# Reordering tile 1's way into the expert lookup, the attention's scaling, and the mix of two gather streams in a one-core decoder step

**Profiler page.** The page is one execution under the profiler, slowest core; times in us unless marked ns, Lnnn a source line. Parts: engine busy times, 40 slices in busy tenths (PEclk is TensorE's granted clock), DMA queues, the critical chain, the costliest instruction groups (busy, mean ns, idle before and its releaser), DMA issues.

```text
span 2068.8 us, 16416 instructions
## 1 busy us (share of the span) xinstructions
PE 1489.2 (72%) x5226; PEld 523.3 (25%) x5226; DVE 1126.1 (54%) x3155; ACT 196.4 (9%) x532; POOL 1041.2 (50%) x1119
## 2 busy tenths in 40 slices
PE   6879976578888666664666677666666666677997
PEld 4475643344323322210111111111111111111221
DVE  2266867876002677777755565575666667422000
ACT  2411114234001000000100000010000000100000
POOL 3032432233343646655666666665555555666664
PEclk9789987789899878879999999999888898999999
DMA  9586868899575989887989999998888888999997
GB/s 321 192 324 216 284 249 335 323 370 379 184 274 186 360 328 358 344 324 297 353 336 355 358 377 363 348 347 336 329 319 310 313 314 301 364 371 366 382 370 292
DMA packets 208055, 664.74 MB, mean 321 GB/s; under 512 B 19521, under 2 KB 49457, under 8 KB 207841
## 3 DMA queue, kind: packets, MB, share of 16 engines
q0 software_dynamic: 157728, 571.78, 73.5%
q1 hardware_dynamic: 50240, 91.92, 12.4%
HBM read 658.02 MB, written 5.60 MB: 321 GB/s over the span
## 4 chain that ended last, share of the span: by engine, by line
PE 27%; DVE 21%; DMA 15%; another core or an unknown queue 14%; issue 11%; POOL 10%; ACT 2%; DVEq 0%; SPq 0%; ACTq 0%; POOLq 0%
PE bank L724 11%; POOL area_r L1520 10%; DVE area_r L1370 7%; DMA area_r<-in_u_tab,eid 7%; DMA area_r<-in_v_tab,eidT 6%; PE bank L513 5%; PE bank L633 3%; PE bank L671 2%; DMA area_w<-in_v_cache 1%; DMA area_w<-in_w_in 1%; PE bank L456 1%; PE bank L594 1%; DVE area_w L1298 1%; DVE area_w L1294 1%
## 5 line engine op out<-in xcount | busy, mean ns | idle before, releaser
L724 PE MATMUL bank<-area_r,area_c 128*32 128x512 f32 (+1 forms) x1632 | 738.8, 656 | 284.0 <-DMA area_r<-in_v_tab,eidT 254.6
L1370 DVE CUSTOM_DVE_ANT_0 area_r<-area_r,bank 128x1024 f32<-128x1024 f32 x544 | 648.6, 1216 | 335.3 <-DMA area_r<-in_u_tab,eid 294.7
L1520 POOL DMA_INDIRECT area_r<-in_u_tab,eid x544 | 514.8, 946 | 619.5 <-DVE hid L1370 385.6
L1520 POOL DMA_INDIRECT area_r<-in_v_tab,eidT x544 | 510.9, 939 | 392.2 <-PE bank L724 207.3
L724 PE MATMUL bank<-area_r,area_v 128*32 128x512 f32 (+1 forms) x544 | 291.0, 665 | 112.5 <-DMA area_r<-in_v_tab,eidT 102.9
L724 PEld LDWEIGHTS bank<-area_r,area_c 128*32 128x32 f32 (+1 forms) x1632 | 143.8, 115 | 840.3 <-DMA area_r<-in_v_tab,eidT 506.2
L513 PE MATMUL bank<-area_w,area_t 128*128 128x384 f32 (+1 forms) x448 | 161.0, 516 | 19.6 <-issue 14.1
L671 PE MATMUL bank<-area_t,area_w 128*128 128x128 f32 (+1 forms) x512 | 129.5, 417 | 10.3 <-ACT area_x L824 7.8
L724 PEld LDWEIGHTS bank<-area_r,area_v 128*32 128x32 f32 (+1 forms) x544 | 52.0, 116 | 281.6 <-DMA area_r<-in_v_tab,eidT 178.9
L513 PEld LDWEIGHTS bank<-area_w,area_t 128*128 128x128 f32 x448 | 85.9, 196 | 85.3 <-issue 34.4
L671 PEld LDWEIGHTS bank<-area_t,area_w 128*128 128x128 f32 x512 | 84.2, 209 | 58.8 <-issue 57.2
(11 more groups left out here) (167 smaller groups left out, 996.1 us busy)
## 6 DMA issues: line engine op xcount, KB each, us to landing
area_w<-in_w_in SPq DMA_DIRECT2D x12, 1536.0 KB, 10.3
area_w<-in_w_q SPq DMA_DIRECT2D x16, 1024.0 KB, 8.1
area_w<-in_k_cache SPq DMA_DIRECT2D x8, 1920.0 KB, 21.1
area_w<-in_v_cache SPq DMA_DIRECT2D x8, 1920.0 KB
area_r<-in_u_tab,eid POOLq DMA_INDIRECT x544
area_r<-in_v_tab,eidT POOLq DMA_INDIRECT x544
area_w<-in_w_out SPq DMA_DIRECT2D x4, 2048.0 KB, 7.8
area_w<-in_w_in SPq DMA_DIRECT2D x2, 2048.0 KB, 15.4
```

The lines of the kernel that those rows point to most:

```text
L724: mm = pe.matmul(acc[CG * g:CG * g + m, e, :], wd[g][:, c * CG:c * CG + m], v_ring[s][:, e * 512:(e + 1) * 512], start=False, stop=False, ...
L1370: vec.tensor_tensor_reduce(out=u_ring[s], in0=u_ring[s], in1=x_cur, scale=1.0, scalar=0.0, op0=ALU.mult, op1=ALU.add, accum_out=hid[t % 2] ...
L1520: nc.gpsimd.indirect_dma_start(out=ring[s], out_offset=None, in_=table, in_offset=bass.IndirectOffsetOnAxis(ap=where, axis=0)).then_inc(la ...
```

**Timings so far.**

| | before |
|---|---|
| median of 3 runs | 2058.46 us |
| the profiled execution's own time | 2070.56 us |
| its span | 2068.8 us |
| granted TensorE clock, mean | 0.905 |
| PE busy | 1489.2 us (72%) |
| DVE busy | 1126.1 us (54%) |
| POOL busy | 1041.2 us (50%) |
| ACT busy | 196.4 us (9%) |
| moved by DMA | 664.74 MB, mean 321 GB/s |
| share of it by the gathers' queue | 571.78 MB |

**Reference program.**

```python
# attention: 12 heads of 64; p = exp(s - max), den = sum(p), o = (p @ v) / den
x = x + concat([gmlp(h), attention(h)]) @ w_out          # 1024 x 1024
xn = rmsnorm(x) * ffn_norm
q = (xn @ w_q).reshape(T, 8, 2, 128)                     # 8 heads, 2 halves
s = einsum("thcd,hcnd->thcn", q, sub_keys)               # 128 keys for each half
s1, i1 = top_k(s[:, :, 0], 16); s2, i2 = top_k(s[:, :, 1], 16)
cand = s1[..., :, None] + s2[..., None, :]               # 256 candidates a head
top_s, pos = top_k(cand, 16)
eid = take_along_axis(i1[..., None] * 128 + i2[..., None, :], pos)
g = softmax(top_s)
hid = gelu(einsum("thkd,td->thk", u_tab[eid], xn))       # table one, 16384 x 1024
x = x + einsum("thk,thkd->td", g * hid, v_tab[eid])      # table two, 16384 x 1024
y = rmsnorm(x) * final_norm
```

**Change tried.** It has four parts.

- Tile 1's output projection is followed at once by its normalisation and by the queries, key scores and routing of its first three heads (`EARLY = 3`); the other tiles' projections come after, with 4 `weigh` beside each half in place of 9. Heads 0 to 2 are then done for tiles 2 to 4, heads 3 to 7 for tiles 1 to 4. The residual of tiles 1 to 3 is added on TensorE and copied by ScalarE, not added by VectorE. The ring of query weights has three places, not two.
- In the attention of tiles 1 to 3 VectorE no longer multiplies the probabilities by 1/den; ScalarE makes a diagonal matrix of 1/den, and TensorE's transposition becomes a matmul with it. The sample's outputs are scaled, staged and stored by ScalarE.
- `route` does both halves' comparison, product and sum in one instruction each, and multiplies by 128 and adds in one: 12 linked steps, not 13. Its places among the steps change, as do those of some small operations (`copy_eidT`, `finish_y`, the order of ScalarE's work for each tile).
- GpSimd issues 32 gathers of table two (not 64) before the next of table one, and then 3 of table one for 2 of table two until table one's end; before it was 2 to 1 at first, then 1 to 1, then 1 to 2. What is left of table two follows.

```diff
--- before.py
+++ after.py
@@ -53,7 +53,7 @@
 
 
 GROUPS = P // NSAMP
-LINKS = 13
+LINKS = 12
 STEPS = [HEADS] * (NT - 1) + [HEADS // GROUPS]
 FIRST = [sum(STEPS[:t]) for t in range(NT)]
 NSTEP = sum(STEPS)
@@ -61,13 +61,14 @@
 DOTS_FIRST, DOTS_PROJ = 12, 68
 ROUTE_PROJ = {4: 2, 11: 3, 18: 4}
 ROUTE_ATT = {2: 5, 7: 6, 12: 7}
-ROUTE_STEP = ({g: [g + 1] for g in range(8, 16)} | {16: [17, 18]} | {g: [g + 2] for g in range(17, 24)}
+ROUTE_STEP = ({g: [g + 2] for g in range(8, 14)} | {15: [16], 16: [17, 18]} | {g: [g + 2] for g in range(17, 24)}
               | {g: [2 * g - 22, 2 * g - 21] for g in range(24, 31)})
 TOPS_ATT = 16
-V_LEAD = 64
-V_BESIDE = 9
-V_PER_HEAD = 8
-EID_AT = 92
+V_LEAD = 32
+V_BESIDE = 4
+V_PER_JOB = 12
+EARLY = 3
+EID_AT = {52: 2, 110: 3}
 
 
 def build(nc, x_p, x_s, k_cache, v_cache, gains, w_in, ln_gb, w_sT, b_sT, w_out, w_q, keysT, u_tab, v_tab,
@@ -318,6 +326,27 @@
 
         def dots_by_group(i):
             return DOTS_PROJ + (SLOTS - DOTS_PROJ) * (i - NG0 + 1) // N_ITER
+
+
+        JOBS = ([(h, [0]) for h in range(HEADS)] + [(h, [1]) for h in range(EARLY)]
+                + [(h, list(range(2, NT))) for h in range(EARLY)] + [(h, list(range(1, NT))) for h in range(EARLY, HEADS)])
+        SCORED = [(t, h) for h, ts in JOBS for t in ts]
+        score_at = {th: i for i, th in enumerate(SCORED)}
+        LAST_JOB = {h: max(i for i, job in enumerate(JOBS) if job[0] == h) for h in range(HEADS)}
+        EARLY_END = HEADS + EARLY
+
+        def job_tokens(i):
+            ts = JOBS[i][1]
+            return TILES[ts[0]][0], sum(TILES[t][1] for t in ts)
+
+        def scores_through(i):
+            return sum(len(ts) for _, ts in JOBS[:i + 1])
+
+        def s_of(t, h):
+            n = TILES[t][1]
+            if t == 0:
+                return s_first[0:n, h, :]
+            return s_early[0:n, h, :] if t == 1 and h < EARLY else s_rest[0:n, t - 1, h, :]
 
         def wait_apart(engine, what, value):
             engine.wait_ge(what, value)
@@ -552,13 +582,19 @@
 
             def turn_probs(u):
                 r, n = span(ATT[u])
-                pe.wait_ge(normed, u + 1)
+                if ATT[u][0] != "s":
+                    pe.wait_ge(normed, NORMED[u])
+                else:
+                    pe.wait_ge(exped, u + 1)
                 if u >= 2:
                     pe.wait_ge(pT_ready, u - 1)
                 for j, a in enumerate(range(0, n, P)):
                     w = min(P, n - a)
-                    if ATT[u][0] != "s":
+                    if u < NU0:
                         mm = turn(half(4 + u % 2)[0:w, j * r:(j + 1) * r], score_of(u)[0:r, a:a + w], r)
+                    elif ATT[u][0] != "s":
+                        mm = pe.matmul(half(4 + u % 2)[:, j * r:(j + 1) * r], score_of(u)[:, a:a + w], diag[u % SR],
+                                       start=True, stop=True)
                     else:
                         rows = ident[0:r, 0:r].rearrange("p (g w) -> p g w", w=CG)[:, :, 0:GROWS]
                         out = half(4 + u % 2)[0:w, j * SROWS:(j + 1) * SROWS].rearrange("p (g w) -> p g w", w=GROWS)
@@ -628,20 +664,31 @@
                         return w_o_half[k // (KD // 2)][:, k % (KD // 2), lo:hi]
                     return w_o_cols[c][:, k, lo - c * 512:hi - c * 512]
 
-                if t < SAMP:
-                    for k in range(KD):
+                for k in range(KD):
+                    if t < SAMP:
                         mm = pe.matmul(ps[0:n, :], featT[:, k, a:a + n], w(k, c * 512, (c + 1) * 512),
-                                       start=(k == 0), stop=(k == KD - 1))
-                else:
-                    for k in range(KD):
+                                       start=(k == 0), stop=(t == 0 and k == KD - 1))
+                    else:
                         for g, (lo, hi) in enumerate(OUT_COLS):
                             pe.matmul(ps[CG * g:CG * g + n, 0:hi - lo], featT[:, k, a:a + n],
                                       w(k, c * 512 + lo, c * 512 + hi), start=(k == 0), stop=False)
+                    if tokens and k in (2, 5):
+                        weigh_first(tokens // 3)
+                if t > 0:
                     pe.wait_ge(x_in[t], 32)
-                    for g, (lo, hi) in enumerate(OUT_COLS):
+                    for g, (lo, hi) in enumerate(OUT_COLS if t == SAMP else ((0, 512),)):
                         mm = pe.matmul(ps[CG * g:CG * g + n, 0:hi - lo], ident[0:n, 0:n],
                                        x_tile[t][0:n, c * 512 + lo:c * 512 + hi], start=False, stop=True)
                 mm.then_inc(out_done, 1)
+                if tokens:
+                    weigh_first(tokens - tokens // 3 * 2)
+
+            made = [0]
+
+            def weigh_first(n):
+                for j in range(made[0], made[0] + n):
+                    weigh(0, j)
+                made[0] += n
 
             def turn_xn(t):
                 n = TILES[t][1]
@@ -781,32 +829,37 @@
             turn_eid(0)
             pe.wait_ge(w_out_again[0], 16)
             project_out(1, 0)
+            turn_weights(0)
             pe.wait_ge(w_out_again[1], 16)
             project_out(1, 1)
-            turn_weights(0)
+            pe.wait_ge(eidT_ready, 1)
             start_sum(0)
-            made = [0]
-
-            def weigh_first(n):
-                for j in range(made[0], made[0] + n):
-                    weigh(0, j)
-                made[0] += n
-
-            pe.wait_ge(eidT_ready, 1)
+            weigh_first(V_BESIDE)
+            turn_xn(1)
+            pe.wait_ge(xnT_ready, 4)
+            pe.wait_ge(x2_ready, 4)
+            for i in range(HEADS, EARLY_END):
+                queries(i)
+                weigh_first(4)
+                key_scores(i)
+            for c in range(2):
+                pe.wait_ge(q_copied[c], EARLY_END)
+            pe.wait_ge(s_ready, scores_through(EARLY_END - 1))
             for t in range(2, NT + 1):
-                for c in range(2):
-                    if t < NT:
-                        project_out(t, c)
-                        weigh_first(V_BESIDE)
-                turn_xn(t - 1)
+                if t < NT:
+                    project_out(t, 0, V_BESIDE)
+                    project_out(t, 1, V_BESIDE)
+                if t >= 3:
+                    turn_xn(t - 1)
             pe.wait_ge(xnT_ready, 2 * NT)
             pe.wait_ge(x2_ready, 2 * NT)
-            queries(1, 0)
-            for h in range(HEADS):
-                if h < HEADS - 1:
-                    queries(1, h + 1)
-                key_scores(1, h)
-                weigh_first(V_PER_HEAD)
+            queries(EARLY_END)
+            for i in range(EARLY_END, len(JOBS)):
+                if i + 1 < len(JOBS):
+                    queries(i + 1)
+                key_scores(i)
+                if i + 1 < len(JOBS):
+                    weigh_first(2 if i < EARLY_END + EARLY else V_PER_JOB)
             turn_eid(1)
             weigh_first(V_OF[0] - made[0])
             for t in range(1, NT):
@@ -815,8 +868,8 @@
                 start_sum(t)
                 for j in range(V_OF[t]):
                     weigh(t, j)
-                    if 1 <= t < SAMP - 1 and j == EID_AT:
-                        turn_eid(t + 1)
+                    if t == 1 and j in EID_AT:
+                        turn_eid(EID_AT[j])
 
         @block.scalar
...
                     for u in group(i - 2):
                         if ATT[u][0] != "s":
                             store_heads(u)
+                        else:
+                            stage_sample(u)
+                    for u in group(i):
+                        if u >= NU0 and ATT[u][0] != "s":
+                            weigh_diagonal(u)
                     if i - NG0 == TOPS_ATT:
                         exp_tops(0)
+
+            def weigh_diagonal(u):
+                act.wait_ge(summed_up, u + 1)
+                act.wait_ge(p_turned, max(u - SR + 1, 0))
+                nc.scalar.activation(diag[u % SR], ident[:], ACT.Copy,
+                                     scale=att[:, 4 * (u % (2 * SR)) + 3:4 * (u % (2 * SR)) + 4]).then_inc(normed, 1)
+
+            def stage_sample(u):
...
+                n = TILES[t][1]
+                for c in range(2):
+                    act.wait_ge(out_done, 2 * t + c + 1)
+                    for g, (lo, hi) in enumerate(OUT_COLS if t == SAMP else ((0, 512),)):
+                        ins = copy(x_tile[t][0:n, c * 512 + lo:c * 512 + hi], half(4 + c)[CG * g:CG * g + n, 0:hi - lo])
+                    ins.then_inc(x2_ready, 1)
 
             def exp_tops(t):
                 n = TILES[t][1]
...
-            for g in range(GROUPS):
-                copy(wd[g].rearrange("p (a b) -> p a b", a=KD), ident[:].unsqueeze(1).to_broadcast([P, KD, P]), 0.0).then_inc(wz, 1)
+            clear(0)
+            clear(1)
+            copy_weights(0)
+            read_out(1)
             square_x2(1)
-            copy_weights(0)
+            copy_xnT(1)
```

(178 more changed lines are left out.)

118 lines of the change are left out of this document (67 added, 51 removed).

**After the run.** The kernel now needs 5.1% more time.

The changed kernel is slower: 2165.81 us median (10 runs, 2156.21 to 2174.69) against 2059.6 us (10 runs, 2049.22 to 2065.79), a ratio of 1.0513 (95% interval 1.0489 to 1.0537). Its profiled execution took 2167.97 us, with a span of 2166.2 us, 97.4 us more than before. It moves the same bytes, VectorE is busy 57.6 us less, and the mean granted clock is 0.880, not 0.905.

A forecast was written before the change was run, and what follows sets the result against it. The prediction took the kernel as mostly bound by moving gathered rows, weakest just behind the attention. Gains of 35, 8, 3 and 4 us summed to 50 us, so about 2008 us, range 1970 to 2048.

The forecast's parts named there:

- The lossy middle shrinks: Where two routings share a step (321 GB/s): more table-two gathers go to the 368 GB/s tail; 8 us gained despite more VectorE stalls.
- The strongest way to the other side: Tail: 235 table-two gathers at 1.65 us if clock fell to 0.86, 47 us; 20 us stalls; about 2125 us; slower 0.06.
- The first scores near 545 us: Behind the attention: tile 1's scores some 110 us earlier, 48 gathers into idle transfer time, up to 70 us, counted as 35.
- The scaling taken off VectorE: In the attention: 17.6 us busy leaves VectorE while waiting for cache loads; with doubled TensorE passes, 3 us gained.
- Shorter routing: In VectorE's routing: the shorter form gains 4 us.

**Why the prediction was wrong.**

The forecast was 2008 us (1970 to 2048), with a chance of 0.06 that the kernel would be over 1% slower; the kernel takes 2165.81 us where the kernel before takes 2059.6 us. A step below is 16 gathers of table one, the rows of one head of one tile; steps 8 to 15 are tile 1, 16 to 31 tiles 2 and 3. The tail is what is left of table two after the last gather of table one. A query job is TensorE's making of one head's queries and key scores for several tiles.

The main cause is how the gathers of table two were redistributed, in two ways that the runs part. With 8 instead of 12 of them weighed after each query job the changed kernel took 2130.55 us, so 35 us go to TensorE, VectorE and the one gather queue waiting in turn, once a head of tile 1. With the old mix (2 to 1, then 1 to 1, then 1 to 2) and 5 per job it took 2076.85 us, so a further 54 us go to the mix of 3 to 2. (The last run also turns row numbers and does some of ScalarE's work at other points, as that order needs, and no run has 5 per job at 3 to 2 alone.) About 13 us over the kernel before, 2063.46 us beside that run, are left.

- **"The lossy middle shrinks, more of table two goes to the tail, where 368 GB/s are moved": counted as 8 us gained, by the runs 54 us lost.** This is the step that failed worst. I compared two mean rates. What counts is what one more gather of table two costs in each place. In the steps of tiles 2 and 3 there are holes, since VectorE stands in routing and the ring of table one stays full, and TensorE has time. Between the run at 3 to 2 with 8 per job and the run with the old mix and 5 per job, 86 gathers more took 69 us more there, 0.80 us each; between the two kernels the same 86 took 81 us, 0.94 us each. In the tail 105 of them took 157 us in the two runs, 1.50 us each. The change sent 137 more into the tail.

The windows of the changed kernel (length, busy time and instructions of PE, PEld, DVE, ACT and POOL, granted clock, DMA share, GB/s) in steps 17 to 23, 24 to 30, and the tail:

```profile
1061.00:1362.00 301.00, 163.03 (x304) 29.98 (x302) 192.34 (x470) 6.86 (x12) 175.07 (x187) 0.87 0.84 324
1362.00:1699.00 337.00, 176.44 (x310) 32.45 (x310) 244.89 (x704) 8.76 (x15) 175.75 (x189) 0.81 0.79 295
1820.00:2100.00 280.00, 270.38 (x784) 69.66 (x782) 1.66 (x3) 3.98 (x9) 182.90 (x195) 1.00 0.98 368
```

The kernel before in steps 18 to 23 and 24 to 30:

```profile
1079.00:1363.00 284.00, 194.27 (x385) 35.88 (x385) 168.25 (x433) 1.59 (x2) 180.41 (x193) 0.95 0.94 357
1363.00:1736.00 373.00, 240.32 (x460) 44.85 (x461) 251.84 (x775) 7.48 (x14) 210.46 (x225) 0.88 0.85 320
```

A step of tile 2 takes 43.5 us with 10.6 of table two and 47.6 us with 16. It did not get shorter in proportion, and so fewer bytes a second went through. The granted clock was lower too (0.87 and 0.81, not 0.95 and 0.88), but in steps 17 to 23 TensorE stood waiting for gathers for 126 of the 301 us, so its speed was hardly what held them:

```profile
PE bank L772 <- DMA area_r<-in_v_tab,eidT: 126.2, 59, 10.0
```

In tile 1, where the query jobs are in the chain of waits, what the lower clock costs was not parted from the rest.

- **The strongest way to the other side had the count right and the mechanism wrong.** It put the kernel at 2125 us. It named 235 gathers for the tail, and there were 235 (98 before, not the 96 that it states), but it charged them only if the granted clock fell to 0.86. The clock stayed at 1.00 there. Its price of 1.65 us doesn't follow from its row either: 92.4 us of TensorE for 69 gathers, at a clock of 0.86, are 1.56 us each, 25 us in place of its 47. TensorE is busy 270 of 280 us all the same, GpSimd waits for it 120 times in that stretch, 60.2 us in all, and its weight loads wait for gathers 128 times, 60.7 us in all (waiter, what it waits for, us in total, times, longest):

```profile
POOL area_r L1594 <- PE bank L772: 60.2, 120, 3.6
PEld bank L772 <- DMA area_r<-in_v_tab,eidT: 60.7, 128, 2.8
```

Each waits for the other by turns, so TensorE and the transfers (DMA share 0.98) both have almost nothing to give in the tail; which of them sets its 1.50 us was not isolated. The busy time of TensorE alone would be weak proof: the Trainium skill says in "Perfetto Trace Analysis", section "Tensor Engine Instruction (MATMUL, LD_WEIGHTS)", that the profiler computes the end of a matmul from its size and a delay and does not observe it. By that rule the 60.2 us for which another engine waits on it are the better witness here, and they agree.

- **"The first scores near 545 us, and 48 gathers pulled into idle time, worth 35 us": the time of the scores was about right, the gain was not.** VectorE started on the first scores at 537 us and the first row numbers were there at 547 us. But the 32 gathers of table two in front of them in the one queue wait for TensorE, so the first of table one left at 591 us, 77 us earlier than before and not 110. No idle transfer time was filled: by 700 us 157 gathers of table one and 52 of table two were out, before 142 and 70, so 209 against 212. Then the next step took 90 us in place of 39: 25 us behind TensorE's query job, and 26.7 us of VectorE waiting for head 3, which it asks for while heads 1 and 2 are unfinished. This step of 88 to 96 us is in every run with the early heads, and none removed it. By the end of tile 1's gathers of table one the changed kernel was 33 us behind (1015 against 982 us) with 10 fewer of table two done. With the old mix and 5 per job it was 29 us ahead there (953 us), but with 32 fewer of table two done, and the 32 came back in the tail as 48 us (205 against 157 us): an early start that is bought by holding table two back is paid for there.

- **The waiting in turn was missed altogether.** Twelve of table two per query job bring 18 of table one with them at 3 to 2, and one job gives tile 1 the row numbers of 16. So TensorE, VectorE and the queue waited in turn once a head, and steps 10 to 13 took 48 to 57 us; with 8 per job they took 41 to 45 us. I read the diff of each engine alone and did not count what one job hands to the next. The cost is 35 us (2165.81 against 2130.55 us).

- **"The scaling taken off VectorE is worth 3 us": the traces show no gain.** VectorE was relieved (129 to 97 us busy in the attention), but the transposition became a matmul with a diagonal, with 180 matmul records in place of 90. It waits 13.6 us for ScalarE's diagonals where the old one waited 12.5 us for VectorE's products, so the wait was handed on and not saved. TensorE's busy time rose from 105 to 125 us at a lower granted clock (0.77, not 0.86). Tile 1's projection started 8 us later in these two executions, and about 7 us later on average over all traces, with ranges that overlap (492.5 and 498.4 us, against 497.7 to 506.3 us in six). No run isolates this part; it is read from the traces.

- **"Shorter routing, 4 us":** a routing without long waits fell from about 10.4 to 9.8 us. No run isolates what that is worth; nothing of it shows in the time.

A rival that fell: that 3 to 2 lets the ring of table one run dry where 1 to 1 does not. With VectorE's routing broken up by four dot products the changed kernel took 2109.4 us, 56 us less, but the kernel before with the same edit took 2011.89 us, 52 us less. The holes exist at either mix, and the 86 gathers of table two by which steps 16 to 31 differ took 81 us with the edit (742 against 661 us) as without it (798 against 717 us).

**What to carry to other kernels.**

Price work that is moved from one stretch to another by what one more piece costs in each, from two kernels or two stretches that differ in their number, and never by the mean rate of the stretch: one gather more cost 0.80 to 0.94 us here where another engine left holes, and 1.50 us in the tail, though the tail has the higher mean rate. Where several engines run fixed programs and share an in-order queue, count for each hand-over what one round consumes and what it supplies; if the first is not smaller, they wait in turn, once a round. If one engine's long serial piece empties a transfer queue, cut it up with the work that frees the buffers before touching the order of the transfers: four dot products put inside each routing took 52 us off the kernel before.

**What the hardware showed that was not expected.**

The same routing on VectorE takes 9.7 to 10.1 us in some places and 12 to 15.4 us in others. The difference is in waits between one of its operations and the next, up to 4.6 us, which the profile shows as ended by its own operations or by nothing it can name. In the two-routing steps of the changed kernel the first of the pair took 13 to 15 us and the second 9.5 to 10 us. How much is being transferred does not tell the two apart. Windows of the changed kernel under one routing in the attention (9.8 us), under the second of a pair (9.9 us) and under a long one (15.4 us):

```profile
322.00:332.00 10.00, 4.30 (x40) 2.85 (x38) 8.24 (x36) 2.98 (x10) 0.00 (x0) 0.75 1.03 406
1398.00:1408.00 10.00, 6.74 (x10) 1.24 (x11) 8.24 (x35) 0.00 (x0) 4.99 (x6) 0.62 0.98 365
1212.00:1228.00 16.00, 9.52 (x20) 1.79 (x20) 8.59 (x37) 0.00 (x0) 5.54 (x6) 1.00 0.79 315
```

The cause is open; no run isolates it.

At the 410 GB/s of the first of these windows one gather of 512 KB passes in 1.28 us. They are windows of the changed kernel under that long routing, from 1212.3 to 1227.7 us:

```profile
1214.00:1219.00 5.00, 2.42 (x6) 0.49 (x6) 1.53 (x8) 0.00 (x0) 3.78 (x5) 1.00 1.03 410
1219.00:1224.00 5.00, 3.06 (x7) 0.58 (x7) 1.93 (x9) 0.00 (x0) 0.07 (x1) 1.00 1.03 409
1224.00:1229.00 5.00, 2.53 (x6) 0.36 (x4) 4.27 (x12) 0.00 (x0) 0.00 (x0) 1.00 0.06 25
```

GpSimd has nothing to issue after 1219 us, since all six buffers of table one are taken, and at 1224 us the transfers stop from 409 to 25 GB/s until VectorE comes back. The Trainium skill gives about 436 GB/s as the peak of the DMA ports in "SBUF — State Buffer", section "SBUF: two separate sides"; the 410 GB/s here, over 5 us, are 94% of it. The tail's 368 GB/s are 84%; whether TensorE or the transfers themselves keep it there, no run tells.
